# The sample transposes of an mLSTM head one chunk later, and the normaliser sum one projection earlier

## The edit

In the head loop the transposes of the keys move from behind the second chunk of o to behind the third, with their ScalarE readers, and the sample transposes with their readers from the third to the fourth, on ScalarE now with one more scaled copy, of the 32 sample rows, into ktok. VectorE's corrections of kst and vst and its first four vm go from ahead of the last split of za to behind it, the copy of the sample values into kv4 from the second chunk to the third, and the sums of the normaliser (from wsb_set to nn_ev) from the third chunk of za to the last of o, where the copy of the sample keys goes behind its split. The wait for part_free goes from ScalarE's loop to VectorE, ahead of the loop.

```diff
--- before.py
+++ after.py
@@ -663,14 +663,14 @@
                         last = nc.tensor.matmul(ps[:, X5, 384:416], kv4[:, 0, j, :], qk[:, j, TP:T],
                                                 start=(j == 0), stop=(j == 1))
                     last.then_inc(s_mm, 1)
-                if c == 1:
+                if c == 2:
                     pe.wait_ge(p_set, h + 1)
                     for j in range(2):
                         for t in range(2):
                             last = pe.transpose(ps[:, X5, DH * t + P * j:DH * t + P * j + P],
                                                 qk[:, 2 + j, P * t:P * t + P], ident[:])
                     last.then_inc(kt_t, 1)
-                if c == 2:
+                if c == 3:
                     pe.wait_ge(kt_ev, h + 1)
                     pe.wait_ge(kv4_set, 2 * h + 2)
                     for j in range(2):
@@ -965,17 +965,19 @@
 
             for c in range(CHUNKS):
                 split_hi(H0 + 4 + 5 * h, c)
-                if c == 1:
+                if c == 2:
 
                     act.wait_ge(kt_t, h + 1)
                     nc.scalar.activation(ktok[:, 0, :], ps[:, 5, 0:DH], ACT.Identity,
                                          scale=gq[:, 0, ds(h + 64, 1)])
                     nc.scalar.activation(ktok[:, 1, :], ps[:, 5, DH:2 * DH], ACT.Identity,
                                          scale=gq[:, 1, ds(h + 64, 1)]).then_inc(kt_ev, 1)
-                if c == 2:
+                if c == 3:
                     act.wait_ge(kvs_t, h + 1)
                     nc.scalar.activation(kst[:], ps[:, 5, 0:DH], ACT.Identity, scale=gq[:, 2, ds(h + 64, 1)])
                     nc.scalar.activation(vst[:], ps[:, 5, DH:2 * DH], ACT.Copy)
+                    nc.scalar.activation(ktok[0:S, 2, :], ps[0:S, 5, 0:DH], ACT.Identity,
+                                         scale=gq[0:S, 2, ds(h + 64, 1)])
                     nc.scalar.activation(vtok_h[0:S, 2, 0:DH], ps[0:S, 5, DH:2 * DH],
                                          ACT.Copy).then_inc(kvs_ev, 1)
             act.wait_ge(nn_ev, h + 1)
@@ -987,7 +989,6 @@
                     act.wait_ge(vt_t, h + 1)
                     nc.scalar.activation(vtok_h[:, 0:2, 0:DH], ps[:, 5, :].rearrange("p (t v) -> p t v", t=2),
                                          ACT.Copy).then_inc(vt_ev, 1)
-                    act.wait_ge(part_free, 9)
                     act.wait_ge(inter_mm, 2 * h + 2)
                     nc.scalar.activation(tiles[:, 0:DH + 1], ps[:, 4, 0:DH + 1], ACT.Copy).then_inc(tiles_set, 1)
                 if c == 1:
@@ -1328,6 +1329,7 @@
 
 
         dve.wait_ge(vr_out, 32 * GROUPS)
+        dve.wait_ge(part_free, 9)
         nc.vector.memset(qm[:], 0.0)
         nc.vector.memset(fold_t[:, S:], 0.0)
         for par in range(2):
@@ -1444,10 +1446,6 @@
                     turn_blocks(h, 2 + c)
                 if c == 1:
                     add_n(h, 0)
-                if c == 3:
-                    dve.wait_ge(silu_k, 3 * h + 3)
-                    nc.vector.tensor_copy(kv4[:, 0].rearrange("p j (n s) -> p j n s", s=S),
-                                          bc(qk[:, 2:4, TP:T], 2, [P, 2, P // S, S])).then_inc(kv4_set, 1)
                 split_lo(H0 + 3 + 5 * h, c)
                 if c == 0:
                     dve.wait_ge(k_ev, 3 * h + 3)
@@ -1465,39 +1463,11 @@
                     dve.wait_ge(cn_set, h + 1)
                     nc.vector.transpose(cst[:].rearrange("p j r -> p (j r)"),
                                         cn[:].rearrange("p j r -> p (j r)")).then_inc(cst_ev, 1)
-
-
-            for c in range(CHUNKS):
-                if c == 0:
-                    turn_blocks(h, 4)
-                    turn_blocks(h, 5)
-                if c == 1:
-                    turn_blocks(h, 6)
-                    turn_blocks(h, 7)
-                    add_n(h, 1)
-                if c == 1:
-                    dve.wait_ge(v_ev, h + 1)
-                    nc.vector.tensor_copy(kv4[:, 1].rearrange("p j (n s) -> p j n s", s=S),
-                                          bc(vz[:, :, TP:T], 2, [P, 2, P // S, S])).then_inc(kv4_set, 1)
                 if c == 3:
-                    dve.wait_ge(kvs_ev, h + 1)
-                    for rows in (slice(S, 2 * S), slice(3 * S, P)):
-                        nc.vector.scalar_tensor_tensor(kst[rows], ps[rows, 5, 0:DH], gq[rows, 2, ds(h + 64, 1)],
-                                                       kst[rows].bitcast(F32), ALU.mult, ALU.subtract)
-                    nc.vector.tensor_tensor(vst[2 * S:P], ps[2 * S:P, 5, DH:2 * DH], vst[2 * S:P].bitcast(F32),
-                                            ALU.subtract).then_inc(st_lo, 1)
-                    dve.wait_ge(st_lo, h + 1)
-                    for b in range(4):
-                        of_sequence(h, b)
-                split_lo(H0 + 4 + 5 * h, c)
-                if c == 0:
-                    dve.wait_ge(s_mm, h + 1)
-                    dve.wait_ge(w_exp, h + 1)
-                    nc.vector.scalar_tensor_tensor(W[:, 0:384], ps[:, 5, 0:384], DH ** -0.5, W[:, 0:384],
-                                                   ALU.mult, ALU.mult)
-                    nc.vector.scalar_tensor_tensor(W[0:S, 384:416], ps[0:S, 5, 384:416], DH ** -0.5,
-                                                   W[0:S, 384:416], ALU.mult, ALU.mult).then_inc(p_set, 1)
-                if c == 2:
+                    dve.wait_ge(silu_k, 3 * h + 3)
+                    nc.vector.tensor_copy(kv4[:, 0].rearrange("p j (n s) -> p j n s", s=S),
+                                          bc(qk[:, 2:4, TP:T], 2, [P, 2, P // S, S])).then_inc(kv4_set, 1)
+
                     dve.wait_ge(wsb_set, h + 1)
                     for j in range(2):
                         nc.vector.scalar_tensor_tensor(
@@ -1510,6 +1480,38 @@
                                                mybir.AxisListType.X, ALU.add))
                     of_head = nacc[:, :, 0:NB, ds(h, 1)].squeeze(3)
                     nc.vector.tensor_tensor(of_head, of_head, added, ALU.add).then_inc(nn_ev, 1)
+
+            for c in range(CHUNKS):
+                if c == 0:
+                    turn_blocks(h, 4)
+                    turn_blocks(h, 5)
+                if c == 1:
+                    turn_blocks(h, 6)
+                    turn_blocks(h, 7)
+                    add_n(h, 1)
+                split_lo(H0 + 4 + 5 * h, c)
+                if c == 2:
+                    dve.wait_ge(v_ev, h + 1)
+                    nc.vector.tensor_copy(kv4[:, 1].rearrange("p j (n s) -> p j n s", s=S),
+                                          bc(vz[:, :, TP:T], 2, [P, 2, P // S, S])).then_inc(kv4_set, 1)
+                if c == 0:
+                    dve.wait_ge(s_mm, h + 1)
+                    dve.wait_ge(w_exp, h + 1)
+                    nc.vector.scalar_tensor_tensor(W[:, 0:384], ps[:, 5, 0:384], DH ** -0.5, W[:, 0:384],
+                                                   ALU.mult, ALU.mult)
+                    nc.vector.scalar_tensor_tensor(W[0:S, 384:416], ps[0:S, 5, 384:416], DH ** -0.5,
+                                                   W[0:S, 384:416], ALU.mult, ALU.mult).then_inc(p_set, 1)
+                if c == 3:
+
+                    dve.wait_ge(kvs_ev, h + 1)
+                    for rows in (slice(S, 2 * S), slice(3 * S, P)):
+                        nc.vector.scalar_tensor_tensor(kst[rows], ps[rows, 5, 0:DH], gq[rows, 2, ds(h + 64, 1)],
+                                                       kst[rows].bitcast(F32), ALU.mult, ALU.subtract)
+                    nc.vector.tensor_tensor(vst[2 * S:P], ps[2 * S:P, 5, DH:2 * DH], vst[2 * S:P].bitcast(F32),
+                                            ALU.subtract).then_inc(st_lo, 1)
+                    dve.wait_ge(st_lo, h + 1)
+                    for b in range(4):
+                        of_sequence(h, b)
 
             for c in range(CHUNKS):
                 split_lo(H0 + 5 + 5 * h, c)
```

## The computation

```python
proj = einsum('btd,dn->btn', rmsnorm(x, g_pre), w_in)        # q, k, v, o, za, gates, ...
q, k = silu(causal_conv4(q_pre, k_pre)); v = v_a              # per head: (T, 256)
s   = einsum('bthd,bshd->btsh', q, k) * wts
num = einsum('btsh,bshd->bthd', s, v) + sc_inter * einsum('bhvk,bthk->bthv', C, q)
den = sum(s, axis=2) + sc_inter * einsum('bhk,bthk->bth', n, q)
h   = num / maximum(abs(den), exp(-m_row))
C_new = decay * C + einsum('bsh,bshv,bshk->bhvk', ws, v, k)   # per sample, and for the prompt
n_new = decay * n + einsum('bsh,bshk->bhk', ws, k)
y_a = sigmoid(o) * headnorm(h) * silu(za)
```

## Baseline

| | |
|---|---|
| time, median of 3 runs | 1485.4 us (1484.69 to 1485.48) |
| profiled execution, its time | 1485.48 us |
| its span | 1483.9 us |
| PE busy | 1468.9 us (99%) |
| DVE busy | 889.1 us (60%) |
| ACT busy | 622.7 us (42%) |
| mean granted TensorE clock | 0.997 |

### Profiler output for the unedited kernel

How to read it: one execution, slowest core, us unless ns; L and a number is a source line. 1 busy time by engine, 2 the same in 40 slices (tenths; PEclk the granted TensorE clock), 3 DMA queues, 4 the chain that set the end, 5 groups by cost and what they waited for, 6 DMA issues and landing times. The chain is left out here.

```text
span 1483.9 us, 31273 instructions
## 1 busy us (share of the span) xinstructions
PE 1468.9 (99%) x11147; PEld 1450.8 (98%) x11147; DVE 889.1 (60%) x1481; ACT 622.7 (42%) x877; POOL 184.9 (12%) x331
## 2 busy tenths in 40 slices
PE   9999999999999999999999999999999999999996
PEld 9999999999999999999999999999999999999996
DVE  7756565564434447676767677777777544545444
ACT  6433333333333335444544444545453433333452
POOL 4000000001000000303030303030312000000000
PEclk9999999999999999999999999999999999999998
DMA  7664655557555568595959596969696655655543
GB/s 227 216 165 137 179 156 169 168 146 235 185 172 177 178 190 209 154 293 155 304 153 291 155 298 162 287 175 278 171 279 167 214 176 173 181 172 189 173 157 141
DMA packets 310006, 289.62 MB, mean 195 GB/s; under 512 B 82728, under 2 KB 297456, under 8 KB 309168
## 3 DMA queue, kind: packets, MB, share of 16 engines
q1 hardware_dynamic: 291424, 243.05, 58.6%
q0 software_dynamic: 18288, 45.97, 9.1%
q10 hardware_dynamic: 256, 0.10, 0.0%
HBM read 263.62 MB, written 25.42 MB: 195 GB/s over the span
## 5 line engine op out<-in xcount | busy, mean ns | idle before, releaser
L1085 DVE TENSOR_TENSOR wlo<-raw,whi 128x1024 fp32r<-128x1024 f32 x416 | 507.6, 1223 | 524.0 <-ACT whi L818 523.1
L444 PE MATMUL ps<-xh,whi 128*128 128x288 f32 x2560 | 762.2, 298 | 0.0
L446 PE MATMUL ps<-xh,wlo 128*128 128x288 f32 x2560 | 755.5, 295 | 0.0
L818 ACT ACTIVATE whi<-raw 128x1024 fp32r<-128x1024 f32 x416 | 440.4, 1059 | 748.7 <-PE ps L446 726.3
L445 PE MATMUL ps<-xl,whi 128*128 128x288 f32 x2560 | 754.6, 295 | 0.0
L444 PEld LDWEIGHTS ps<-xh,whi 128*128 128x128 f32 x2560 | 481.3, 188 | 6.9 <-issue 6.2
L446 PEld LDWEIGHTS ps<-xh,wlo 128*128 128x128 f32 x2560 | 480.7, 188 | 0.0
L445 PEld LDWEIGHTS ps<-xl,whi 128*128 128x128 f32 x2560 | 480.4, 188 | 0.2
L445 PE MATMUL ps<-yl,whi 128*128 128x288 f32 x512 | 151.5, 296 | 0.0
L444 PE MATMUL ps<-yh,whi 128*128 128x288 f32 x512 | 150.8, 294 | 0.0
L446 PE MATMUL ps<-yh,wlo 128*128 128x288 f32 x512 | 150.7, 294 | 0.0
(11 more groups left out here) (353 smaller groups left out, 1090.1 us busy)
## 6 DMA issues: line engine op xcount, KB each, us to landing
raw<-in_w_in_dram SPq DMA_DIRECT2D x320, 512.0 KB, 4.0
raw<-in_w_pb_dram SPq DMA_DIRECT2D x32, 512.0 KB, 3.5
Cin<-in_state_mlstm_C_dram POOLq DMA_DIRECT2D x16, 1024.0 KB, 8.7
Xb<-in_state_mlstm_C_dram SPq DMA_DIRECT2D x256, 64.0 KB, 3.7
out_dram<-Cin POOLq DMA_DIRECT2D x16, 1024.0 KB, 6.3
raw<-in_w_pa_dram SPq DMA_DIRECT2D x32, 512.0 KB, 3.5
raw<-in_w_out_dram SPq DMA_DIRECT2D x32, 512.0 KB, 3.5
part_d<-part POOLq DMA_DIRECT2D x8, 288.0 KB, 3.1
```

The costliest lines, as they stand in the source:

```text
L444: nc.tensor.matmul(out, whi[:, c, kk, cols], mh_[:, k, :], start=(k == 0), stop=False)
L446: last = nc.tensor.matmul(out, wlo[:, c, kk, cols], mh_[:, k, :], start=False, stop=(k == KT - 1))
L818: nc.scalar.activation(whi[:, c], raw[:, c], ACT.Copy).then_inc(hi_ready, 1)
L1085: nc.vector.tensor_tensor(wlo[:, c], raw[:, c], whi[:, c].bitcast(F32), ALU.subtract).then_inc(lo_ready, 1)
```

## On the chip

The kernel now needs 0.6% more time.

| | before | after |
|---|---|---|
| time, median | 1485.32 us (1484.69 to 1485.48, 4 runs) | 1494.45 us (1492.83 to 1495.14, 4 runs) |
| ratio | | 1.006, 95% interval 1.0043 to 1.0079 |
| span of the profiled execution | 1483.9 us | 1492.9 us |
| DVE busy | 889.1 us | 888.1 us |
| ACT busy | 622.7 us | 626.3 us |

The change makes the kernel slower by 9.1 us. Busy time hardly says so: ScalarE has 3.6 us more, eight times the copy into ktok, and VectorE 1.0 us less. The loss is in what TensorE waits for. The first view is the waits of the kernel after, PE alone (us in total, times, longest); before, neither of the two lines is there.

What follows compares the result with a forecast made beforehand. TensorE was taken to bound the kernel where the change acts; a new wait of 0.4 to 0.6 us a head, 3.2 to 4.8 us over eight heads, gave 1489.0 us, range 1485.3 to 1492.5.

Steps and rivals of the forecast that it cites:

- the mechanism that it named: Fourth chunk of o, each head: sample transposes now follow it, so TensorE newly waits for VectorE's corrections, 0.4 to 0.6 us.
- only 2.5 us of slack: Before the change: VectorE's corrections ended at 684.27, the transposes of v waiting for them were issued at 686.78.
- The size of that wait: Transposes of v: a new TensorE wait of about 0.4 to 0.6 us a head, 3.2 to 4.8 over eight heads.
- The sum: From issue of the sample transposes: ScalarE 2.63 us, corrections 1.00 and 0.43, ready at 4.1; TensorE wants them at 3.73.
- Most moves have slack: Whole change: taken alone, most moves were said to have slack; the step that matters is the fourth chunk.
- The price of the extra copy: Scaled copy of ktok on ScalarE, each head: about 0.36 us, counted in the chain from sample transposes to corrections.
- the later key transposes: Key transposes after the third chunk of the o projection instead of the second: slack, since their readers are far away.

## Review

### Why the prediction was wrong

The changed kernel takes 1494.45 us; the prediction said 1489.0, with a range up to 1492.5. The direction held, and so did the mechanism that it named, but it sized that one too small and put a second cause, VectorE's wait for part_free, at nothing without a reason. With that wait alone back on ScalarE the kernel took 1490.56 us, inside the range: it is the unpriced wait that carried the time out of it. (The two causes, 5.6 and 3.9 us, add up to 0.4 more than the loss of 9.1, since the kernel before took 1485.32 us beside the changed kernel and 1484.94 to 1485.04 beside the others.)

- **Main cause, 5.6 of 9.1 us: the sample transposes one chunk later, a wait in every head.** The prediction saw that ScalarE's copies of kst and vst and VectorE's corrections would now follow the last chunk of o, that the transposes of v behind the next chunk need them, and that only 2.5 us of slack was there to lose. That is what happened: TensorE waits eight times for the corrected vst, where it had waited for it in no head before. With the transposes of keys and samples, their readers, the copy of the sample values and the corrections put back, and VectorE's wait back on ScalarE, the kernel took 1485.0 us against 1485.04 before; with the wait back but the transposes late it took 1490.56.
- **The size of that wait failed: 0.4 to 0.6 us a head was predicted, 0.7 is measured** (5.6 us over eight heads). The sum took the corrections to be ready 4.1 us behind the issue of the sample transposes, and TensorE to want them 3.73 us behind it. The trace has 4.38 (691.67 less 687.29) and about 3.61 (one distance of 0.13 after the last load at 690.77). Most of the first difference is handovers, for which the sum had left 0.04 us in all (2.63 for ScalarE and 1.43 for VectorE make 4.06): the trace has 0.15 us from the end of ScalarE's last copy to VectorE's first correction, and 0.11 us from the end of the vst correction to TensorE's next load. The Trainium skill, Perfetto Trace Analysis, section DVE / Act Engine Instruction, says that an instruction's shown end is the moment at which its writes are acknowledged, and that the semaphore has to travel after it. The trace agrees in that neither of these two starts at the shown end of what it waits for; which part of the 0.15 and 0.11 us is the semaphore's isn't shown. The rest is ScalarE's split, which starts 0.39 us behind the issue and not 0.33. On TensorE's side the sample transposes take 0.46 us to the next load, not 0.53. About 0.07 us a head comes back in the transposes behind the wait, which are issued faster (0.39 us to the next load's start, not 0.46).
- **"Most moves have slack" failed for the one move that was not priced: VectorE's wait for part_free, 3.9 us.** The prediction didn't name this move. GpSimd raises the semaphore when the last store of part has landed, at about 559.5 us. In ScalarE's head loop it had long been raised when it was asked for, at about 612.6 us in the kernel before. Ahead of the loop VectorE idled 5.44 us for it and then still had some 2.9 us of memsets to do before the first bcrow; TensorE wanted bcrow at 560.4 and got it at 562.9. The kernel before with only this move took 1488.82 us against 1484.94. With VectorE's wait put behind its memsets in the changed kernel, this loss was gone: 1490.58 us, the same as with the wait on ScalarE (1490.56).
- **A part of that second loss is the clock.** After the 2.6 us wait the granted clock stood at 0.50, 1.2 GHz, from 563.7 to 567.1, and matmuls started 0.24 us apart instead of 0.13: 1.5 us on top of the wait's 2.5. Behind the eight waits of 0.7 us the granted clock stayed at 1.00. The Trainium skill, TensorE: Matmul & The Clock Gate, Part 1, says that the clock has two levels and goes by how busy the array has been. The trace agrees, with levels of 1.00 and 0.50 and, in the head loop, a fall behind the long wait alone. In the kernel before with only this wait moved, the three runs of ten whose mean granted clock stayed at 0.997 took 1487.0 to 1487.3 us, so an estimate from them is 2.2 us for the wait (the middle one, 1487.19, less 1484.94) and the rest of the 3.9 for the clock.
- **The price of the extra copy was taken too simply.** The prediction counted its 0.36 us a head in the chain. Without it, and with VectorE's wait back on ScalarE, the kernel won only 0.9 us over eight heads, where eight times 0.36 would be 2.9, since VectorE's split, put ahead of the corrections, ends at 690.00 and the last copy at 689.98. With both out of the way (no copy, corrections ahead of the split) the time fell by 2.9 us, from 1490.56 to 1487.67. The 2.6 us that remain over the kernel before (1485.04) are what the later chunk costs without these two; where the transposes stood early, the copy cost nothing (1485.0 us). Corrections ahead of the split with the copy kept were not tried.
- **Right:** the moved normaliser sums and the later key transposes have slack. The sums stayed moved in the kernel that took 1485.0 us. The key transposes were not tried alone, but no trace has a wait of TensorE for or behind them that the kernel before lacks, and eight waits of 0.7 us already make up the 5.6.

### What to carry to other kernels

A wait that moves to another engine is priced by what stands behind it there: list the work of that engine between the wait and the next thing that the bounding engine needs. For each transfer of work to a later slot, subtract the chain's length from the slack with the handovers between engines (0.11 and 0.15 us here), and follow both inputs of each step: where two paths end together, removing one is worth little (0.9 us here, not 2.8). Where a wait on TensorE is long, look at the granted clock behind it and add what it takes (1.5 us here).

### What the runs showed of the hardware

One wait of 2.6 us on TensorE in the middle of dense matmuls was followed, 0.8 us after they had resumed, by 3.4 us at 1.2 GHz; waits of 0.7 us, once every 77 us, were not. The kernel before with only the wait for part_free moved to VectorE shows the same behind a wait of 2.3 us. Its ten runs spread over 4.4 us (1486.99 to 1491.39), the shorter the higher their mean granted clock (0.997 down to 0.994); those of the changed kernel with the wait back on ScalarE and the transposes back in their places spread over 0.7 us (1484.84 to 1485.57).
